# The first 32 conditioning units of a decoder layer, loaded by even and odd partitions in place of by column halves

### What is the reference?

```python
ada = jax.nn.silu(c) @ lp['w_ada'] + lp['b_ada']          # c (9, 2048), w_ada (2048, 12288)
sh1, sc1, g1, sh2, sc2, g2 = [a[:, None, :] for a in jnp.split(ada, 6, axis=-1)]
mix, states = mixer(x * (1 + sc1) + sh1, attend, conv_buf, h0, lp)
...
x = layer_norm(ALPHA * x + (1 + g1) * mix, lp['ln_g'][0], lp['ln_b'][0])
gt, up = jnp.split((x * (1 + sc2) + sh2) @ lp['w_ffn_in'], 2, axis=-1)
f = (jax.nn.silu(gt) * up) @ lp['w_ffn_out']
x = layer_norm(ALPHA * x + (1 + g2) * f, lp['ln_g'][1], lp['ln_b'][1])
```

### Which lines change?

The 32 A units of INIT are loaded by two transfers of 64 partitions each, the even ones and the odd ones, with all 2048 columns (8 KB for each partition). TensorE waits for both before the first matmul of such a unit. Since a transfer now writes both column halves of a slot, it waits for both releases. The same double wait is put on all other loads of INIT and on the first four of QS, which are still made in column halves.

```diff
-                if st_ is INIT and pos not in INIT.A:
+                if st_ is INIT and pos in INIT.A:
+                    if not first:
+                        sp.wait_ge(raw_used[s][0], k)
+                        sp.wait_ge(raw_used[s][1], k)
+                    for h in range(2):
+                        sp.dma_start(raw[h:P:2, s, :], rows[h:P:2, :]).then_inc(raw_in[s][h], 16)
+                    return
+                if st_ is INIT:
                     size = EARLY * 2 * P
+                whole = st_ is INIT or (st_ is QS and pos < RAW_SLOTS)
                 for h, part, spot in halved(size):
-                    if not first:
-                        sp.wait_ge(raw_used[s][h], k)
+                    sp.wait_ge(raw_used[s][h], k)
+                    if whole:
+                        sp.wait_ge(raw_used[s][1 - h], k)
                     sp.dma_start(raw[:, s, spot], rows[:, part]).then_inc(raw_in[s][h], 16)
...
                     s, k = st_.raw(i, st_.A[u])
+                    for h in range(2):
+                        pe.wait_ge(raw_in[s][h], k * 16 + 16)
                     for q in range(4):
-                        if q % 2 == 0:
-                            pe.wait_ge(raw_in[s][q // 2], k * 16 + 16)
                         ins = pe.matmul(bank[6][32 * q:32 * q + 32, :], condp[:, 4 * q + u % 4, :],
```

### What does the profiler show before the change?

The page is one execution under the profiler, slowest core; times in us unless marked ns, Lnnn a source line. Parts: engine busy times, 40 slices in busy tenths (PEclk is TensorE's granted clock), DMA queues, the critical chain, the costliest instruction groups (busy, mean ns, idle before and its releaser), DMA issues.

```text
span 1775.4 us, 34441 instructions
## 1 busy us (share of the span) xinstructions
PE 1737.5 (98%) x13514; PEld 1602.9 (90%) x13514; DVE 899.8 (51%) x1632; ACT 711.3 (40%) x1076; POOL 157.1 (9%) x271
## 2 busy tenths in 40 slices
PE   8989999999999999999999999999999999999997
PEld 3558879888999998889988899999999999999997
DVE  3233346655656655565873344444444444444565
ACT  2223227764545443343563333333333333333344
POOL 0001312213322311100000000000000000000001
PEclk9999999999999999999999999999999999999998
DMA  9998878766655647985647855545555454544552
GB/s 362 381 379 302 296 245 299 281 215 237 193 179 176 208 149 277 348 322 173 213 146 258 290 208 165 165 128 163 163 192 182 161 167 159 168 151 138 166 166 80
DMA packets 114151, 384.05 MB, mean 216 GB/s; under 512 B 14941, under 2 KB 15325, under 8 KB 113662
## 3 DMA queue, kind: packets, MB, share of 16 engines
q1 hardware_dynamic: 103248, 349.82, 57.1%
q0 software_dynamic: 10208, 32.32, 5.6%
q10 hardware_dynamic: 590, 0.44, 0.1%
HBM read 373.48 MB, written 9.03 MB: 215 GB/s over the span
## 4 chain that ended last, share of the span: by engine, by line
PE 90%; DMA 5%; DVE 2%; ACT 1%; SPq 1%; issue 1%; POOL 0%; POOLq 0%; ACTq 0%; DVEq 0%
PE bank L714 26%; PE bank L716 25%; PE bank L715 25%; DMA raw<-in_w_units 4%; PE bank L721 3%; PE bank L761 3%; PE bank L739 2%; PE bank L887 1%; SPq L478 1%; DVE wlo L377 1%; PE bank L1007 1%; PE bank L923 1%; DMA mgate<-mg 0%; ACT z L1510 0%; PE bank L954 0%
## 5 line engine op out<-in xcount | busy, mean ns | idle before, releaser
L714 PE MATMUL bank<-xhi,wlo 128*128 128x288 f32 x2544 | 759.2, 298 | 2.3 <-DVE wlo L377 1.7
L715 PE MATMUL bank<-xlo,whi 128*128 128x288 f32 x2544 | 751.0, 295 | 0.0
L716 PE MATMUL bank<-xhi,whi 128*128 128x288 f32 x2544 | 748.7, 294 | 0.0
L377 DVE TENSOR_TENSOR wlo<-raw,whi 128x1024 fp32r<-128x1024 f32 (+2 forms) x468 | 510.2, 1127 | 381.2 <-ACT whi L369 373.9
L369 ACT CAST whi<-raw 128x1024 fp32r<-128x1024 f32 (+2 forms) x468 | 434.6, 969 | 424.2 <-PE bank L716 273.8
L714 PEld LDWEIGHTS bank<-xhi,wlo 128*128 128x128 f32 x2544 | 477.5, 188 | 15.6 <-issue 13.7
L716 PEld LDWEIGHTS bank<-xhi,whi 128*128 128x128 f32 x2544 | 479.6, 189 | 0.0
L715 PEld LDWEIGHTS bank<-xlo,whi 128*128 128x128 f32 x2544 | 478.4, 188 | 0.6
L716 PE MATMUL bank<-hhi,whi 128*128 128x288 f32 x704 | 208.7, 296 | 0.0
L714 PE MATMUL bank<-hhi,wlo 128*128 128x288 f32 x704 | 208.3, 296 | 0.0
L715 PE MATMUL bank<-hlo,whi 128*128 128x288 f32 x704 | 205.2, 292 | 0.0
(11 more groups left out here) (332 smaller groups left out, 1674.9 us busy)
## 6 DMA issues: line engine op xcount, KB each, us to landing
raw<-in_w_units SPq DMA_DIRECT2D x556, 512.0 KB, 6.1
raw<-in_w_ffn_out_units SPq DMA_DIRECT2D x64, 384.0 KB, 3.1
raw<-in_w_ffn_out_units SPq DMA_DIRECT2D x64, 320.0 KB, 3.3
raw<-in_w_units SPq DMA_DIRECT2D x16, 448.0 KB, 8.6
mgate<-mg POOLq DMA_DIRECT2D x32, 144.0 KB, 4.3
mgl<-mgate POOLq DMA_DIRECT2D x16, 288.0 KB, 6.9
bz<-relrow POOLq DMA_DIRECT2D x16, 192.0 KB, 3.6
xt<-in_x SPq DMA_DIRECT2D x8, 288.0 KB, 7.4
```

Source lines behind the costliest of these rows:

```text
L377: nc.vector.tensor_tensor(wlo[e][:, part], raw[:, s, spot], f32(whi[e][:, part]), ALU.subtract).then_inc(raw_used[s][h], 1)
L714: pe.matmul(acc, wt[1][:, w], x[0][:, c, :], start=start, stop=False)
L715: pe.matmul(acc, wt[0][:, w], x[1][:, c, :], start=False, stop=False)
L716: return pe.matmul(acc, wt[0][:, w], x[0][:, c, :], start=False, stop=stop)
```

### How long did it take before?

| | |
|---|---|
| time, median of 3 runs (lowest to highest) | 1774.49 us (1772.01 to 1778.57) |
| the profiled execution: its own time, its span | 1777.09 us, 1775.4 us |
| TensorE busy over the span | 1737.5 us (98%) |
| from 0 to 126 us: TensorE busy, granted clock, share of the DMA engines, GB/s | 109.09 us, 0.93, 0.99, 373 |
| from 126 to 240 us: the same | 110.85 us of 114, 1.00, 0.86, 302 |
| from 240 to 1775 us: the same | 1517.60 us of 1535, 0.99, 0.59, 197 |

### What was predicted before the run?

The prediction took the weight stream to bound the kernel up to about 126 us, with TensorE busy nearly without a break afterwards. It summed 1774.5 - 2.5 + 0.5 = 1772.5 us, between 1764 and 1780.

### Faster or slower?

The kernel now needs 0.54% more time.

The changed kernel takes 1787.46 us (median of 8 runs, 1781.36 to 1790.08) against 1777.99 us for the kernel before in the same runs. The ratio is 1.0054, with a 95% interval of 1.0041 to 1.0067: it is slower by some 9.6 us.

What follows compares the result with a forecast made beforehand.

Steps and rivals of the forecast that it cites:

- The larger packets: INIT's 32 A units: 33.6 MB take 82 us at 410 GB/s; a 3% higher undisturbed rate saves 2.5 us.
- The coupling: INIT refills wait for the second half too, 0.5 to 0.9 us later; queue absorbs most; 0.5 us charged in all.
- Idle time of TensorE: Before INIT's conditioning matmuls TensorE idles 10.0 us for weights; all idle time there caps the gain at 10 to 11 us.
- The strongest way to slower: Later releases deepen dips around the G unit: 0.8 us in each of eight turns, 6.4 us, giving 1781 us.
- What INIT loses reaches the end almost whole: After about 126 us TensorE is busy nearly without a break, so INIT's gain or loss reaches the end almost whole.

### Why was the prediction wrong?

1787.5 us lies above the forecast of 1772.5 us and above its range of 1764 to 1780. Of the 15 us between, 3.5 are no matter of the change: the forecast started from 1774.5 us for the kernel before, the median of three runs, and eight runs gave 1778.0. The rest is: 2.0 us less were forecast for the change, 9.6 us more were measured. The change was given 7 chances in 100 to be slower by over 0.5%, and was slower by 0.54%.

**The main cause of the outcome.** With its halves split by partition, a unit can't be started on its first half: TensorE waits for both transfers, and SyncE for both releases. With the wait for both arrivals alone, on the old column-half transfers, the kernel takes 1.0034 times as long as before; with the wait for both releases alone 1.0017 times; with both 1.0054 times, as with the whole change. They cost mainly through TensorE's clock. Behind the longer stops (TensorE's idle times before units whose weights haven't landed) it is at 1.2 GHz when the product matmuls begin, and 21 of them then take up to 4.95 us in place of 2.96. That is 7 us in four of the seven turns, 5.2 of them on the chain of waits; 9.7 us were lost by 240 us. With useless matmuls put into the stops, and all waits kept, the changed kernel drops from 1.0054 to 1.0015; the same matmuls in the kernel before give 1.0014.

**The larger packets were to bring 2.5 us by a rate 3% higher.** The rate did rise where the queue was full, from 421 to 436 GB/s at best, some 3.6%. The time did not follow: with the same waits, 4 KB and 8 KB transfers both give 1.0054. The stretch was not bound by the rate alone: the changed kernel moved 350 GB/s on average from 20 to 120 us, against 377 before. It alternates between waits for the DMA and stretches in which TensorE, and the releases that follow from it, set the pace; the DMA engines' share of 0.99 in the profile before hid this.

**The coupling was charged with 0.5 us in all.** This is the step that failed. Only the later release was weighed, and it was found that a queue six and a half transfers deep would absorb it. The wait that TensorE got for both arrivals was left out of the sum. The two waits together, without any change of the transfers, cost some 9.6 us (1.0054), and the arrival wait alone some 6 us (1.0034). It holds the first half in its slot unread while the second comes in, so that the slot comes free later and fewer transfers stand in the queue: the time from issue to landing fell from 8.3 to 7.0 us by this wait alone, and to 6.3 us with the whole change. The dips to 257 GB/s in the rates before said that the queue was short already; with the change the lowest is 82 GB/s.

**Idle time of TensorE was taken as the whole price of a wait.** The prediction had no term for what comes after. The windows before showed that price already: in the kernel before the granted clock was 0.85 from 20 to 40 us and 0.91 from 40 to 60 us, with the half pace just behind the waits for weights. But it fell on conditioning matmuls, which were waiting for weights anyway, and on none of the product matmuls. The low level shows in the trace behind the long stops. In the changed kernel TensorE stands still from 36.6 to 39.1 us, and the granted clock (third number from the right) falls:

```profile
36.00:38.00 2.00, 0.61 (x6) 0.52 (x5) 1.14 (x5) 1.23 (x2) 0.00 (x0) 0.91 1.00 422
38.00:40.00 2.00, 0.92 (x8) 0.23 (x8) 2.00 (x3) 1.80 (x2) 0.00 (x0) 0.50 1.02 430
```

 The Trainium skill, "TensorE: Matmul & The Clock Gate", section "HAM oscillation — how this bites in real kernels", describes a kernel in which TensorE falls to the lower clock in each tile while it waits for a DMA, and starts the next tile slowly. By that the traces agree, only that here it isn't every turn: 31 of 120 us at the lower level with the change, 17 without.

**The strongest way to slower was named with 1781 us**, by later releases around the product unit at 0.8 us a turn. The direction was right, and the release waits do cost, but they come out as the smaller part: with them alone 1.0017, about 3 us.

**What INIT loses reaches the end almost whole**: this held. 9.7 us were lost by 240 us, and 10.0 us at the end of the span.

**What stays open.** Why the first turn runs at half pace up to 23 us in all kernels in which TensorE waits for both arrivals in its first units isn't settled. A matmul put into the stop before it did not lift it, though TensorE worked nearly without a break from 4.0 to 21.1 us in the kernel that had the added matmuls in the turns too. The kernel before with the same added matmuls ran its first turn at half pace as well, without any arrival wait, so that wait can't be the only reason. It matters little: with the waits in the first four units alone the kernel took 1.0005 times as long as before (0.9991 to 1.0019). The gain by added matmuls also carries a reservation. They change more than the clock: a transfer landed 7.4 us after its issue with them, against 6.3 in the changed kernel. And with them both kernels have some 22 us more work in the stretch and are nearer to being bound by TensorE, which may hide part of what a shorter queue costs by itself. So the share of the clock in the 9.6 us isn't measured exactly.

### What carries over to other kernels?

A load split by partitions must be whole before a matmul over all partitions can start; a split by columns lets work start, and the slot be released, by halves. So before larger packets are bought that way, look at how deep the queue is (time from issue to landing against the time of one transfer) and at what the consumer does behind a wait. Where TensorE waits for weights, read the clock and the mean length of the matmuls behind the wait, and not only the idle time: here, with the stops filled by useless work and the waits kept, most of the loss was gone.

### What did the runs show of the hardware that was not expected?

- Added matmuls without use, some 23 us of busy time, sped the changed kernel up by 7 us, since they kept the clock at its upper level (0.99 in place of 0.87 from 20 to 140 us).
- The granted clock in the profile can't be trusted at a kernel's start. From 7.3 to 20.7 us the changed kernel's matmuls took twice their later time (1.93 us for eight conditioning records, against 0.99 to 1.07 at full pace later), while the profile gives a granted clock of 1.00, up to 36 us. So the 31 us at the lower level, read from the mean of 0.87 from 20 to 140 us, are too few: the matmuls at half pace from 20 to 23 us count there at full clock. Its timeline there (start us, length us):

```profile
15.11 1.93 PE L748 MATMUL bank<-raw,condp 128*32 128x512 f32 x8
16.97 1.89 PE L817 MATMUL bank<-ohr,selt 33*128 33x15 f32 x8
18.79 1.93 PE L748 MATMUL bank<-raw,condp 128*32 128x512 f32 x8
```

The window of that stretch in the changed kernel (the third number from the right is the granted clock):

```profile
0.00:20.00 20.00, 14.56 (x50) 5.06 (x50) 2.05 (x14) 1.62 (x2) 2.41 (x12) 1.00 0.90 339
```

The matmuls of the middle line, L808 in the kernel before, took 1.06 us there, at 14.3 us. The Trainium skill, "TensorE: Matmul & The Clock Gate", section "Seeing it yourself", says that the trace's clock events have been seen to be unreliable; this is such a case, and the length of the matmuls decides.

- Transfers of 64 rows of 8 KB, on every other partition, moved at up to 436 GB/s in slices of 2.5 us in the changed kernel (440 in its variant with fewer release waits), those of 128 rows of 4 KB at up to 421 in the kernel before (423 in its variant with the arrival wait). No run parts the length of the rows from the choice of every other partition.
